# Two transformer blocks on one core: the convolution's sum of squares moved from GpSimd to TensorE, and two sets of transposes moved one step later

**Profiler page.** How to read it: one execution, slowest core, us unless ns; L and a number is a source line. 1 busy time by engine, 2 the same in 40 slices (tenths; PEclk the granted TensorE clock), 3 DMA queues, 4 the chain that set the end, 5 groups by cost and what they waited for, 6 DMA issues and landing times.

```text
span 1598.0 us, 21257 instructions
## 1 busy us (share of the span) xinstructions
PE 1503.4 (94%) x8338; PEld 1188.7 (74%) x8338; DVE 782.5 (49%) x1490; ACT 454.9 (28%) x734; POOL 588.3 (37%) x486
## 2 busy tenths in 40 slices
PE   7999999999999999999999999999999989977885
PEld 6978887878888888877888988775788766544442
DVE  5475657387786863245605602445313354432334
ACT  4342334342222313252414332442223211100001
POOL 5551222434545444553533154510254313321222
PEclk9999999999999999999999999999999999988898
DMA  4250110335445442222322022310143799999995
GB/s 174 104 199 27 53 54 1 132 132 199 170 179 190 182 161 105 105 113 79 112 79 80 27 83 102 115 54 1 43 169 139 302 354 365 370 397 367 394 409 208
DMA packets 37348, 260.92 MB, mean 163 GB/s; under 512 B 7280, under 2 KB 7920, under 8 KB 13184
## 3 DMA queue, kind: packets, MB, share of 16 engines
q1 hardware_dynamic: 31488, 251.13, 41.4%
q0 software_dynamic: 5760, 8.41, 1.7%
HBM read 252.69 MB, written 17.30 MB: 169 GB/s over the span
## 4 chain that ended last, share of the span: by engine, by line
PE 83%; DVE 6%; issue 5%; ACT 2%; POOL 2%; DMA 1%; DVEq 0%; SPq 0%; ACTq 0%; POOLq 0%
PE G L2214 13%; PE G L2216 12%; PE G L2215 12%; PE SA L2802 4%; PE G L2802 4%; PE SA L2214 3%; PE SA L2216 3%; PE SA L2215 3%; PE PB L2216 3%; PE PB L2215 3%; PE PB L2214 3%; PE OB L2411 2%; POOL wl L770 1%; PE PB L2810 1%; PE SA L2682 1%
## 5 line engine op out<-in xcount | busy, mean ns | idle before, releaser
L770 POOL TENSOR_TENSOR wl<-raw,wh 128x512 fp32r<-128x512 f32 x352 | 476.3, 1385 | 676.0 <-ACT wh L925 666.3
L925 ACT ACTIVATE wh<-raw 128x2048 fp32r<-128x2048 f32 x90 | 172.3, 1914 | 270.9 <-PE SA L2216 142.6
L2214 PE MATMUL G<-Hh,wh 128*128 128x512 f32 x544 | 216.4, 398 | 2.6 <-DVE arena L1617 1.4
L2216 PE MATMUL G<-Hh,wl 128*128 128x512 f32 x544 | 212.8, 391 | 0.0
L2215 PE MATMUL G<-Hl,wh 128*128 128x512 f32 x544 | 212.4, 391 | 0.0
L1694 DVE SCALAR_TENSOR_TENSOR arena<-arena,st 128x256 f32<-128x256 f32 x144 | 132.9, 923 | 5.1
L2214 PEld LDWEIGHTS G<-Hh,wh 128*128 128x128 f32 x544 | 102.5, 188 | 23.4 <-issue 2.2
L2216 PEld LDWEIGHTS G<-Hh,wl 128*128 128x128 f32 x544 | 102.4, 188 | 22.2
L2215 PEld LDWEIGHTS G<-Hl,wh 128*128 128x128 f32 x544 | 102.6, 189 | 19.5
L865 POOL DMA_INDIRECT raw<-xn_rows,arena x38 | 36.6, 963 | 131.2 <-PE G L2818 107.5
L2214 PE MATMUL G<-wh,Hh 128*128 128x256 f32 x256 | 77.6, 303 | 1.1 <-POOL wl L770 1.0
(11 more groups left out here) (535 smaller groups left out, 3087.4 us busy)
## 6 DMA issues: line engine op xcount, KB each, us to landing
raw<-in_pieces_dram SPq DMA_DIRECT2D x91, 1024.0 KB, 4.8
arena<-in_pieces_dram SPq DMA_DIRECT2D x24, 1024.0 KB, 4.8
arena<-in_wexp_dram SPq DMA_DIRECT2D x11, 2048.0 KB
dn_w<-in_wexp_dram SPq DMA_DIRECT2D x18, 1024.0 KB
arena<-in_wexp_dram SPq DMA_DIRECT2D x12, 1024.0 KB, 26.9
gu_y<-in_wexp_dram SPq DMA_DIRECT2D x6, 2048.0 KB
gu_z<-in_wexp_dram SPq DMA_DIRECT2D x5, 2048.0 KB, 43.3
gu_h<-in_wexp_dram SPq DMA_DIRECT2D x4, 2048.0 KB, 37.1
```

Source lines behind the costliest of these rows:

```text
L770: ins = pool.tensor_tensor(low_[:, part], whole[:, part], high[:, part], ALU.subtract)
L925: act.activation(split_pair(s)[0], wait_raw(act, sp_list[s]), ACT.Copy).then_inc(S("high_split"), 1)
L2214: pe.matmul(out, ah, bh, start=first, stop=False)
L2216: return pe.matmul(out, al, bh, start=False, stop=last)
```

**Old kernel.**

- time, median of three runs: 1603.84 us (1599.82 to 1608.02)
- time of the profiled execution: 1599.82 us
- its span: 1598.0 us
- mean granted TensorE clock: 0.981
- TensorE (PE) busy: 1503.4 us, 94%
- VectorE (DVE) busy: 782.5 us, 49%
- GpSimd (POOL) busy: 588.3 us, 37%
- ScalarE (ACT) busy: 454.9 us, 28%
- share of PE in the chain that ended last: 83%

**Reference program.**

```python
# first block: attention output and convolution output, each normed over its 512 features
attn_out = nsa_attention(q, k_cmp, v_cmp, k_slc, v_slc, k_win, v_win, gates)
conv_out = short_conv_mixer(hc, cg, bg, conv_w)
mixed = concat([rms_norm(attn_out, g_out[:512]), rms_norm(conv_out, g_out[512:])])
x = x + mixed @ w_o

# second block: two mixers (mLSTM with 4 heads, latent attention with 8 heads)
y_m = sigmoid(o_m) * mlstm_chunkwise(q_m, k_m, v_m, log_i, log_f)
y_a = chunk_causal_mla_attention(q_nope, q_rope, k_nope, k_rope, v)
merged = g_m * (y_m @ w_branch_m) + g_a * (y_a @ w_branch_a)
x = x + gate1 * (merged @ w_out)
# then a mixture of 32 experts, and a last norm
```

**Change tried.** It does three things. (1) The four squared blocks of the convolution are no longer added by GpSimd: TensorE takes the sum over features from all four blocks, by 16 products accumulated in place of 4, and waits for the squares alone. The last square goes into a half of the buffer of the scores and is made by ScalarE after its last unit, when the transposes of the last unit but one are done. (2) In the mLSTM, the transposes of the second head's output come in step 12 in place of 11, and their high and low copies in step 13 in place of 12; the order of the banks is changed accordingly. (3) In the latent attention, the transposes of a finished row of heads come in step 11 (19, 27) in place of step 10 (18, 26), and VectorE subtracts both halves in the same step (11, 19, 27, 35), where it took them in two successive ones.

```diff
@@ plan_groups
     for i in range(6):
         g += [("c3", i, "a")]
-        if i in (2, 3, 5):
-            g += [("yT", {2: 0, 3: 2, 5: 4}[i] + n, "v") for n in range(2)]
+        if i in (2, 4, 5):
+            g += [("yT", 2 * (i // 2 - 1) + n + (2 if i == 5 else 0), "v") for n in range(2)]
@@ build
-        MIXED_AT = {9: (0, 1), 12: (2, 3), 17: (4, 5)}
+        MIXED_AT = {9: (0, 1), 13: (2, 3), 17: (4, 5)}
...
-            return AR(10368 + 512 * (f if f < 3 else 1), 512)
+            return AR(10368 + 512 * f, 512) if f < 3 else SP[:, 0, :]
@@ gpsimd
-            for f in range(1, 4):
-                pool.wait_ge(S("conv_sq"), f + 1)
-                pool.tensor_tensor(SPsq(0), SPsq(0), SPsq(f), ALU.add).then_inc(S("conv_summed"), 1)
-                pool.wait_ge(S("conv_summed"), f)
             wait_freed(pool, "csq", 0)
@@ scalar
                     wait_freed(act, "bg", 3)
-                    if f == 3:
-                        act.wait_ge(S("conv_summed"), 1)
-                    act.activation(SPsq(f), conv[:, f, :], ACT.Square).then_inc(S("conv_sq"), 1)
+                    if f < 3:
+                        act.activation(SPsq(f), conv[:, f, :], ACT.Square).then_inc(S("conv_sq"), 1)
...
+            act.wait_ge(S("probs_transposed"), len(units) - 1)
+            act.activation(SPsq(3), conv[:, 3, :], ACT.Square).then_inc(S("conv_sq"), 1)
             high(16)
@@ vector
-            for t in range(len(aunits) + 5):
+            for t in range(len(aunits) + 4):
...
-                if t >= 11 and (t - 11) % 8 < 2:
-                    q, i = divmod(t - 11, 8)
-                    b = wait_group(dve, "yaT", 2 * q + i)
-                    dve.wait_ge(S("yaT_high"), 2 * q + i + 1)
-                    free_group(dve.tensor_tensor(Ylv[:, 4 * i:4 * i + 4, q * P:(q + 1) * P], b[:, :].rearrange("p (f n) -> p f n", f=4),
-                                                 Yhv[:, 4 * i:4 * i + 4, q * P:(q + 1) * P].bitcast(F32), ALU.subtract), "yaT", 2 * q + i)
+                if t >= 11 and (t - 11) % 8 == 0:
+                    q = (t - 11) // 8
+                    for i in range(2):
+                        b = wait_group(dve, "yaT", 2 * q + i)
+                        dve.wait_ge(S("yaT_high"), 2 * q + i + 1)
+                        free_group(dve.tensor_tensor(Ylv[:, 4 * i:4 * i + 4, q * P:(q + 1) * P], b[:, :].rearrange("p (f n) -> p f n", f=4),
+                                                     Yhv[:, 4 * i:4 * i + 4, q * P:(q + 1) * P].bitcast(F32), ALU.subtract), "yaT", 2 * q + i)
@@ tensor
-                    pe.wait_ge(S("conv_summed"), 3)
+                    pe.wait_ge(S("conv_sq"), 4)
                     for tt in range(NT):
-                        ins = pe.matmul(csq[:, tt:tt + 1], SPsq(0)[:, tt * P:(tt + 1) * P], one, start=True, stop=True)
+                        for f in range(4):
+                            ins = pe.matmul(csq[:, tt:tt + 1], SPsq(f)[:, tt * P:(tt + 1) * P], one, start=f == 0, stop=f == 3)
                     filled(ins)
...
-                if t in (8, 11):
-                    mixed_turned(t // 11)
+                if t in (8, 12):
+                    mixed_turned(t // 4 - 2)
...
-                if t >= 10 and (t - 10) % 8 == 0:
-                    attended_turned((t - 10) // 8)
+                if t >= 11 and (t - 11) % 8 == 0:
+                    attended_turned((t - 11) // 8)
```

**Forecast.** The prediction took TensorE to bound all three changed places. Sum of squares +2.6 us, mLSTM 0 and latent attention +3.2 us gave +5.8 us on 1603.84, about 1609.5 us, with a range of 1603 to 1615.5 us.

**Outcome.** Run time went up by 0.82%.

The changed kernel takes 1618.86 us (median, 1617.32 to 1622.06) against 1605.26 us for the kernel before: a ratio of 1.0082 (95% interval 1.0058 to 1.0105), +13.6 us. The profiled executions differ by 17.8 us, more than the medians, since the one of before was its fastest execution (1599.82 us). Nine executions of the changed kernel are on record, with four of them in its median; all nine have a median of 1617.3 us (1615.0 to 1622.1).

The account below looks back on a forecast made before the run.

Parts of the forecast that it names:

- TensorE bounds all three places, and delays are passed on: All three changed places: TensorE is busy, so added work moves the end; the expert stage's first loads pass the delay on.
- GpSimd's additions were off the path: Sum of squares: GpSimd's three additions (1.28 us each) end 8.8 us before TensorE uses them; removing them frees nothing.
- the last square would be ready in time: Sum of squares: the last square, made behind ScalarE's last unit, is ready in time for TensorE.
- The product goes from 0.86 to 3.4 us: Sum of squares: 4 products take TensorE 0.86 us, 16 take about 3.4 us, so +2.6 us.
- mLSTM, same transposes one step later, 0: mLSTM units: the same transposes one step later, in a stretch where TensorE never waits, cost 0.
- Latent attention, +3.2 us: Latent attention: +0.5 to +1.5 us for each of three rows, from TensorE's waits on VectorE, say +3.2 us.
- The wait for VectorE's output behind the transposes: Latent attention: VectorE writes the next row's first head only after the transposes; TensorE's next value product waits about 0.6 us.
- The wait behind the copies and subtractions: Latent attention: VectorE's next output waits for two copies and two joined subtractions; TensorE waits 0.7 to 1.6 us.
- The strongest way to the other side, handovers at 3 us a row: Latent attention: chained engines make handover waits 3 us a row, giving 1615 us, slower by over 0.5%; slower had 0.24.

**Why the prediction was wrong.**

The prediction said 1609.5 us (1603 to 1615.5), from +2.6 us for the sum of squares, 0 for the mLSTM and +3.2 us for the latent attention. Measured was 1618.86 us against 1605.26, +13.6 us (interval 9.3 to 16.9 us). The main cause is that all three moves put time on TensorE's stream, which is the critical path: by the traces 4.75 us at the sum of squares, 2.0 us in the mLSTM and 3.9 us in the latent attention, 10.7 us together. Two terms of the forecast's sum failed: the mLSTM was put at nothing and cost 2.0 us, and the product with ones was priced by its passes alone (+2.6 us) and cost 4.75 us, about 2 us of it at a lower clock. The single parts, timed: the sum of squares changed alone took 1.0047 times as long (1.0030 to 1.0064), the latent attention changed alone 1.0023 times (1.0006 to 1.0039); by the medians that is 6.1 and 4.3 us.

**TensorE bounds all three places, and delays are passed on: right.** After the latent attention the changed kernel's trace is 17.5 us behind that of before at 1148 us, still 17.5 us at 1250 us, and 17.8 us at the end, though the expert stage in between streams weights at over 350 GB/s for most of its length. In the traces of the other kernels with the same work in that stage the shift changed by -0.3 to +2.4 us behind 1250 us, so this holds to within that spread.

**GpSimd's additions were off the path: right.** They ended 8.8 us before their result was used. Taking them away cut GpSimd's busy time by 4.3 us and gave nothing back: with them gone and TensorE still at four products (three of the four blocks left out of the sum), the stretch from 156 to 290 us grew by 1.0 us, as it did or did more (1.65 and 1.36 us) in two executions where nothing there was changed. That the last square would be ready in time was right too: it ended 0.9 us before TensorE's product began.

**The product goes from 0.86 to 3.4 us: the work right, the term too small.** From its start to the next value product it took 3.55 us, +2.7 us. What the step left out is TensorE's clock. The granted clock between 262 and 290 us, around the product, was 0.94, 0.88, 0.88, 0.82 and 0.82 in five traces with sixteen products (32 passes of a single column in the profile), against 1.00, 0.94, 0.94 and 0.94 in four traces with four (8 passes); in one of those four it had fallen before the product and was full behind it. In the slowest of the five the passes themselves took 6.09 us, where the changed kernel's took 3.69, and the dense product behind them ran at the level of 1.2 GHz as well. The term is 4.75 us on the mean of the traces, and the sixteen products alone in an otherwise unchanged kernel cost 5.3 us (1.0033, 1.0018 to 1.0047), with a mean clock of 0.9753 against 0.9778. A full row PE does not mean a full clock: with only the sixteen products put into the kernel before, the row is busy for 6.00 of 6 us between 276 and 282 us at a granted clock of 0.57. By the Trainium skill ("TensorE: Matmul & The Clock Gate", section "What's actually happening") "the default state is throttled, and activity releases the throttle". The traces agree in so far as the clock followed what TensorE was given to do, 0.9753 against 0.9778 on average when only one-column products were added; why these products should lower it, no run here shows. The stretch at 1.2 GHz comes with four products too, and shorter; that sixteen lengthen it is likely and not certain, as the nine traces overlap at 0.94 and the lower end of the interval of the sixteen products alone, 2.9 us, is hardly above the 2.7 us of their passes.

**mLSTM, same transposes one step later, 0: wrong.** It cost 2.0 us, in the changed kernel's trace and in one more that has this part of the change. TensorE had never waited there, but the forecast asked only whether it had room, and not in which order the banks are reported as filled. One counter in the kernel is raised at each filled bank of PSUM, and a consumer waits until it reaches the bank's number in the kernel's list (`plan_groups`). The change lists the two transposed blocks behind the fifth bank of the projection c3, whose parts run between the mLSTM's units; that bank is opened in the same step but filled two steps later. So the second block, ready at 908 us, was seen by ScalarE only at 914.5 us, when the c3 product ended (ScalarE idle for 5.89 us); VectorE's low part waited 3.33 us for that copy, its next output came late, and TensorE stood for 1.75 us. With the transposes put ahead of the c3 part of the same step, and the list again in the order of filling, transposes and copies were as late as in the change, and the cost was 0.0 us. The Trainium skill puts the principle so ("Trainium Architecture — The Big Picture", section "Inside one NeuronCore"): the engines synchronize only through semaphores, and a wait is for a value. The trace agrees: the copy was released by the product that raised the counter, and not by the one that made its data.

**Latent attention, +3.2 us: right in mechanism, 0.7 us too low, and the rows are not alike.** At a handover the finished row of heads goes to TensorE's transposes and VectorE starts the next row. The wait for VectorE's output behind the transposes was put at 0.6 us and measured 0.61 at each of the three handovers. The wait behind the copies and subtractions was put at 0.7 to 1.6 us, where 0.74 had been, for every row; it measured 1.19 us at the first handover, 0.67 at the second and none at the third, and the 0.74 had been there at the first alone. So the terms of a row were right for the first handover only, and that three of them made nearly the right sum is partly luck. TensorE's waits grew by 2.95 us in all, and the three handovers together cost 3.93 us in the change and 3.94 us when changed alone; the other 1.0 us shows in no wait. An estimate for most of it: without a wait a value product starts 0.17 us before the one ahead of it has ended (1131.59 against 1131.76 us in the kernel before), which four more waits take away, 0.7 us. With the subtractions in two steps again the second wait was 0.59 us at the first handover and the cost 2.34 us, so the late transposes carry more of it (2.3 us) than the joined subtractions (1.6 us).

**The strongest way to the other side, handovers at 3 us a row: not what happened.** They cost 1.3 us a row. The half per cent (8 us) that the forecast stayed inside was passed because three losses add up, and two of them were outside the sum: the 2.0 us of the counter and the clock's 2 us.

**What stays open.** 13.6 us less 10.7 us is 2.9 us, within the interval of the measurement; by the median of all nine executions of the changed kernel, 1617.3 us, it is 1.4 us. In the changed kernel's trace TensorE also ran at 1.2 GHz longer between 690 and 830 us (clock 0.95, 0.99 before), and the stretch from 290 to 867 us, where nothing was changed, grew by 3.3 us. The other four traces with sixteen products had 0.96 to 0.98 there and grew by 1.0 to 1.5 us; two with four products (the kernel before repeated, and only the latent attention changed) had 0.98 and grew by 0.9 and 1.3 us; the one with the three blocks left out had 0.94 and grew by 4.5 us. So some 2 us of the 3.3 go with single executions and not with the change.

**What to carry to other kernels.**

On a core whose TensorE is busy 94% of the time, moving a GpSimd sum that was finished 9 us early onto TensorE is a pure cost, and many products of one column can cost more than their passes, as the granted clock was lower around them. Before moving an operation in a stream that reports progress by one counter, put it where the list order is the order of completion, or its consumer will wait for a stranger: look for a wait whose releaser is not the producer of the data. And when a write must wait for transposes in the same step, expect the wait on both sides of the buffer.

**What the runs showed of the hardware.**

TensorE's granted clock fell to 1.2 GHz at much the same places of the program in one execution after another (up to 1000 us, around 15, 140, 280, 700 and 805 us in the repeat of the unchanged kernel), but for a different time in each, and not in every one: the fastest execution of the kernel before had no such stretch near 280 and 700 us. Sixteen executions of that one kernel took 1603.2 to 1611.1 us, with mean clocks from 0.980 to 0.971 at these two ends. At a granted clock of 0.57 for most of their length the 32 one-column passes took 6.09 us; in the changed kernel, where the clock between 276 and 282 us was 0.83, they took 3.69 us, so small passes too go by this clock.
